# Copying the decode caches from GpSimd's DMA queue instead of SyncE's

**Profile.** One profiled execution on the slowest core, in us unless ns is written; L12 is line 12 of the kernel. 1 busy time (PEld: TensorE's weight loads), 2 busy tenths in 40 slices (PEclk: granted clock), 3 DMA queues, 4 the chain that ended last, 5 costly groups with the idle time before them and its releaser, 6 DMA issues. The chain is left out here.

```text
span 2555.4 us, 36922 instructions
## 1 busy us (share of the span) xinstructions
PE 2128.8 (83%) x11728; PEld 1631.9 (64%) x11729; DVE 1660.5 (65%) x3089; ACT 1114.4 (44%) x2009; POOL 698.8 (27%) x595
## 2 busy tenths in 40 slices
PE   5999999973999984379999929999999999999900
PEld 3788888862777762235555527888888888888700
DVE  2568888875666675248878546856553756457767
ACT  2311111134777780012111126856554767558622
POOL 1025544483111113035656420000000000000066
PEclk7999999996999996689898859999999999999955
DMA  7855555535664455676333146976764858678787
GB/s 256 279 178 181 202 206 202 199 133 183 205 229 137 145 171 180 231 280 239 115 123 124 67 146 231 396 295 252 257 236 174 336 214 316 250 261 303 298 294 250
DMA packets 219922, 560.75 MB, mean 219 GB/s; under 512 B 26639, under 2 KB 40039, under 8 KB 218682
## 3 DMA queue, kind: packets, MB, share of 16 engines
q1 hardware_dynamic: 179598, 439.77, 49.0%
q0 software_dynamic: 25904, 79.17, 8.7%
q10 hardware_dynamic: 14340, 40.78, 4.2%
HBM read 461.18 MB, written 171.04 MB: 247 GB/s over the span
## 5 line engine op out<-in xcount | busy, mean ns | idle before, releaser
L603 DVE SCALAR_TENSOR_TENSOR ARENA<-ARENA,TAPW 128x512 f32<-128x512 f32 (+3 forms) x493 | 316.6, 721 | 0.0
L1842 PE MATMUL OP<-WO,MT 128*128 128x512 f32 x544 | 261.3, 642 | 0.0
L405 POOL TENSOR_TENSOR MS<-SSQ,K 128x1 f32<-128x1 f32 x17 | 164.5, 9676 | 296.1 <-ACT H L459 296.1
L2087 DVE TENSOR_TENSOR GE<-SE,BE 128x256 f32<-128x256 f32 x98 | 36.8, 418 | 273.1 <-PE BE L2129 270.8
L1842 PEld LDWEIGHTS OP<-WO,MT 128*128 128x128 f32 x544 | 112.5, 210 | 138.0 <-issue 137.8
L717 PE MATMUL PJ<-WIN_H,HTH 128*128 128x512 f32 x680 | 172.0, 395 | 14.9 <-ACT HTH L465 11.7
L1998 POOL DMA_INDIRECT XG<-h_rows,IDX x50 | 49.1, 982 | 458.2 <-PE XP L2118 448.7
L1022 ACT ACTIVATE PR<-SBX,NM 128x256 f32<-128x256 f32 (+1 forms) x384 | 171.9, 456 | 1.6 <-PE TB L1109 0.8
L721 PE MATMUL PJ<-WIN_H,HTL 128*128 128x512 f32 x680 | 168.9, 391 | 0.0
L725 PE MATMUL PJ<-WIN_L,HTH 128*128 128x512 f32 x680 | 168.0, 389 | 0.0
L717 PEld LDWEIGHTS PJ<-WIN_H,HTH 128*128 128x128 f32 x680 | 127.2, 189 | 45.7 <-ACT HTH L465 15.9
(11 more groups left out here) (292 smaller groups left out, 4658.2 us busy)
## 6 DMA issues: line engine op xcount, KB each, us to landing
W1E<-in_w_expert_gate SPq DMA_DIRECT2D x64, 1024.0 KB
W3E<-in_w_expert_up SPq DMA_DIRECT2D x64, 1024.0 KB
W2E<-in_w_expert_down SPq DMA_DIRECT2D x64, 1024.0 KB, 11.7
expert_rows<-YE ACTq DMA_DIRECT2D x49, 512.0 KB, 5.7
expert_rows<-NOROWS POOLq DMA_DIRECT2D x3, 5632.0 KB
X<-in_x_prompt SPq DMA_DIRECT2D x32, 512.0 KB
WAD<-in_w_ada SPq DMA_DIRECT2D x16, 1024.0 KB, 5.5
QN<-q_rows SPq DMA_DIRECT2D x48, 256.0 KB, 3.1
```

The lines of the kernel that those rows point to most:

```text
L405: pool.tensor_tensor(MS[:], SSQ[:], const("eps"), ALU.add).then_inc(ms_ready, 1)
L603: ins = nc.vector.scalar_tensor_tensor(out=out, in0=src, scalar=tap, in1=out, op0=ALU.mult, op1=ALU.add)
L1842: mm = nc.tensor.matmul(OP[:, n * 512:(n + 1) * 512], MT[:, k], WO[:, k, n * 512:(n + 1) * 512], start=k == 0, stop=k == KD - 1)
L2087: nc.vector.tensor_tensor(G[:, cols], S[:, cols], BP[:, cols], ALU.mult).then_inc(g_ready, 1)
```

**Starting point.**

| | before |
|---|---|
| median of 3 runs | 2556.86 us (2556.39 to 2560.2) |
| profiled execution | 2556.86 us, span 2555.4 us |
| mean granted TensorE clock | 0.907 of full |
| busy over the span | PE 2128.8, DVE 1660.5, ACT 1114.4, POOL 698.8 us |
| DMA share of queue q1 (SyncE) | 49.0%, 439.77 MB |
| DMA share of queue q0 (POOL) | 8.7%, 79.17 MB |
| copy of K and V rows | 64 issues from SyncE, 1022 to 1024 KB each |

**Computes.**

```python
kext = jnp.concatenate([kbuf, k], axis=1)
vext = jnp.concatenate([vbuf, v], axis=1)
new_k = kext[:, -WIN_MAX:]
new_v = vext[:, -WIN_MAX:]
```

**Change tried.** Who issues the copies, when, and in how many pieces.

SyncE's order loses all 64 copy instructions. POOL issues one copy per sequence for i = 1 to 16, of all 2047 rows (4.19 MB), right after RSTD of tile i; at i = 1 after the three band transfers. The final wait on POOL counts 8 transfers a tensor instead of 32. The same bytes are copied.

```diff
-                def copy_rows(tile, part):
-
-                    if tile:
-                        half, b = divmod(tile - 1, DEC)
-                        first, last = part * (WIN // 4), min((part + 1) * (WIN // 4), WIN - 1)
-                        sp.dma_start(newc[half][b:b + 1, first * DATT:last * DATT], cache[half][b:b + 1, (first + 1) * DATT:(last + 1) * DATT]).then_inc(cache_out[half], 16)
-
                 for i in range(TILES):
...
-                    copy_rows(i, 0)
                     store_qkv(i, 0)
-                    copy_rows(i, 1)
                     store_qkv(i, 1)
                     if i:
                         for c, stretch in finishing(i - 1):
                             store_conv(i - 1, c, stretch)
-                    copy_rows(i, 2)
                     store_qkv(i, 2)
-                    copy_rows(i, 3)
...
-                for part in range(4):
-                    copy_rows(DECT, part)
...
                         for b in range(3):
                             pool.dma_start(dr["band"][b], dr["vec"][:, b * VEC:(b + 1) * VEC].partition_broadcast(P)).then_inc(band_out, 16)
+                    if 1 <= i:
+                        half, b = divmod(i - 1, DEC)
+                        pool.dma_start(newc[half][b:b + 1, 0:(WIN - 1) * DATT], cache[half][b:b + 1, DATT:WIN * DATT]).then_inc(cache_out[half], 16)
...
                 for signal in cache_out:
-                    pool.wait_ge(signal, 16 * 4 * DEC)
+                    pool.wait_ge(signal, 16 * DEC)
```

**Predicted.** TensorE was taken to bound the first stage, with no transfer late. Losses of 11.7 (start), 2.5 (copies 3 to 5) and 27 us (alternate tiles) made 41, added to 2556.9: 2598 us, range 2558 to 2655.

**Outcome.** Run time went up by 2.3%.

The changed kernel takes 2614.86 us (median of 4 runs, 2613.47 to 2617.44) against 2556.62 us; the ratio is 1.0227 with a 95% interval of 1.0209 to 1.0245. It is slower by 58 us, where 41 were forecast.

What follows compares the result with a forecast made beforehand.

Steps and rivals of the forecast that it cites:

- The gain of zero: First stage: no transfer is late today, so taking 64 issues off SyncE gains 0 us.
- POOL's issue costs nothing: One issue a tile on POOL, bounds 0 and 0.87 us, all inside its idle time before MS: 0.
- A piece is one packet of 3 us, and the other queue gets turns by packets: DMA engines: each 65,536-byte piece holds one about 3.0 us; a copy is four, 12 us; queues alternate by packets, not bytes.
- The store of the convolution loses the race and lands 12 us late: Full-width tiles: store ready just behind the copy, lands at 305.4; next convolution 7.5 us late, TensorE feels 5.4.
- Every second tile: Full-width tiles: the store gets through in the next tile, so only copies 6, 8, 10, 12, 14 cost: 27 us.
- the rival "every tile": Loop: every tile is blocked, about 37.1 us instead of 29.5; 88 us in all, 2645 us; chance 0.20.
- Size of one stop: TensorE in a blocked full-width tile: convolution 7.5 us late less 2.1 us of slack, 5.4 us.
- The start: Band transfers and copies 1 and 2 delay SyncE's q store to 129.7; TensorE waits 11.7 us once, bounds 0 and 13.
- Copies 3, 4 and 5: Tiles with narrower convolutions and more idle VectorE time: between 0 and 5.4 us, taken as 2.5 in all.
- the right case: The forecast of alternate tiles blocked, 2575 to 2620 us; chance 0.48.

Runs made afterwards that it cites:

- the small pieces: The changed kernel's copies still from POOL at the same place, but in pieces of 2,848 bytes, two transfers a copy; 2563.1 us, ratio 1.0008 to the kernel before.
- ScalarE's queue: The changed kernel's whole copies issued by ScalarE after it has moved the chunk k, instead of by POOL; 2610.21 us, ratio 1.0187 to the kernel before.
- copies 1 and 2 moved: The changed kernel with copies 1 and 2 issued behind copy 16; 2620.29 us, ratio 1.024 to the kernel before.
- both remedies: The changed kernel with POOL waiting for the convolution's store to land before each copy, and copies 1 and 2 behind copy 16; 2586.79 us, ratio 1.0101.
- the last one: The changed kernel with copies waiting for the convolution's store, and copies 16, 1 and 2 issued after new_conv_prompt's store has landed; 2566.01 us, ratio 1.0021.

**Why the prediction was right, and where its steps missed.**

- **The gain of zero.** Shown: without copies 1.0004. The premise under it was too wide, though. The kernel before has more waits for transfers than the one named: from 60 to 650 us ScalarE waits 15 times, 21.9 us in all, for X loads, 5.8 us for POOL's store of a convolution and 1.2 us for the store of new_conv_prompt. Without the copies its waits for X fell to 5.5 us, and the time stayed.
- **POOL's issue costs nothing.** 0.56 to 0.77 us each, within the bounds, and from tile 1 on POOL stood idle 15 us and more before each MS.
- **A piece is one packet of 3 us, and the other queue gets turns by packets.** Shown by the waves at 251, 254, 257 and 260 us (13 packets with 258.9% of 16 engines' microsecond are 3.2 us each; these windows count a packet by its start, and those of the earlier trace rows too, not by its landing), by the small pieces (1.0008), and by ScalarE's queue (1.0187). "DMA: Bandwidth & Descriptors", section "Queues, rings and completion order", in the Trainium skill says turns go by whole packets: 15 to 15 and 13 to 14 agree. By that rule alone the store of k, ready at an estimated 252.4 (issue and 0.75 us), would have come ahead of the second piece, which started at 254.6; its first packet started at 257.3, behind it, and this measurement decides. The 5 us of q0 alone at 88 to 93 us are of the same kind.
- **The store of the convolution loses the race and lands 12 us late.** The wait of VectorE was forecast at 7.5 us and measured at 7.0 to 8.4 behind copies 6, 8, 10, 12 and 14. The order was even clearer than forecast: the copy was issued ahead of the store of k too, and 1.8 us ahead of that of the convolution instead of 0.6.
- **Every second tile.** This came out, but by luck in one step, which was wrong. I had the copy of the late tile issued after the end of the chain, and the store slipping past it by 0.1 us. In fact MS ran through in 0.59 us, 2.2 us into the chain, and the copy was issued 16 us before the store. No row ahead of the prediction showed MS going through at the start of a chain. The condition of the rival "every tile" (copy still running when the store comes) wasn't met here. With ScalarE's queue it was, and even there, from 286 us on, the waits of the late tiles were too short to stop TensorE.
- **Size of one stop: 5.4 us forecast.** The ten tiles 7 to 16 took 328.0 us, before 294.7 (HTL of tile 6 and of tile 16, in the changed kernel and in the kernel before):

```profile
258.42 1.22 DVE L574 TENSOR_TENSOR HTL<-TP,HTH 128x1024 fp32r<-128x1024 f32 x1 [4.95 <-ACT HTH L455]
...
586.42 1.22 DVE L574 TENSOR_TENSOR HTL<-TP,HTH 128x1024 fp32r<-128x1024 f32 x1 [4.69 <-ACT HTH L455]
```

```profile
237.87 1.23 DVE L584 TENSOR_TENSOR HTL<-TP,HTH 128x1024 fp32r<-128x1024 f32 x1 [3.87 <-ACT HTH L465]
...
532.54 1.23 DVE L584 TENSOR_TENSOR HTL<-TP,HTH 128x1024 fp32r<-128x1024 f32 x1 [3.90 <-ACT HTH L465]
```

  That is 33.3 us more for five stops, 6.7 each. TensorE's wait for H is 5.12 in the tile shown, near the forecast. The missing term is its clock. Two windows of the changed kernel follow (length, busy times of PE, PEld, DVE, ACT and POOL, clock, DMA):

```profile
290.67:292.68 2.01, 2.01 (x10) 2.01 (x11) 0.55 (x1) 0.00 (x1) 0.00 (x0) 0.50 0.44 94
292.68:300.00 7.32, 7.07 (x29) 5.59 (x28) 6.28 (x10) 1.69 (x5) 0.00 (x0) 0.84 0.12 48
```

  After standing 5 us, TensorE turns H at 0.50, the lower of its two levels (1.2 GHz), the eight weight loads take 1.57 us (the row at 290.67) instead of 1.03, and it is at 0.84 on average over the next 7.3 us. That is about 1 us and more a stop which the sum did not have, and it is the step that failed in size.
- **The start: 11.7 us forecast, 14.5 measured** (HTL of tile 2 from 119.94 to 134.56, less the 0.1 us of tile 1). Here is the q store under the band transfers and two copies:

```profile
107.87 0.33 SPq L327 DMA_DIRECT2D q_rows<-ARENA  x1
...
133.03 0.60 ACT L481 ACTIVATE ARENA<-PJ 128x512 f32<-128x512 f32 x1 [19.74 <-DMA q_rows<-ARENA]
```

  The mechanism is the one described, 3.3 us later than forecast (133.0 against 129.7): the copies landed at 120.3 and 132.8, each 4 to 5 us after the 116 and 128 of the forecast, and the loss exceeds even the upper bound of 13.
- **Copies 3, 4 and 5: 2.5 us forecast, 6.0 measured** (2.4 up to tile 3; 3.6 over tiles 5 and 6). I took them by eye between bounds of 0 and 5.4, and it was the weakest term. But by estimate nearly half of the 6.0 is the clock again. Behind the long stop of tile 2 TensorE ran at 0.50 for 3.4 us (134.56 to 138), which costs 1.7, and behind the stop of tile 5 at 0.84 on average for 7.2 us (227.85 to 235), some 1.1. About 3.2 us are the copies' own, inside the bounds: copy 3 by a late q store, copy 4 by a wait of 5.05 us for the store of the convolution.

Together: 14.5 + 6.0 + 33.3 = 53.8 of 55.0 us; the rest lies behind the loop, where VectorE's last long chain takes 36.50 instead of 34.86 us. Each of the three terms was too small, so the forecast named the right case and was 14 us short of the profiled time.

**What to carry to other kernels.**

Before a large copy is given to a second queue, look at the size of its pieces and at which small transfer may be issued behind it: the small one pays for the whole copy, from POOL's queue as from ScalarE's. A copy that nobody waits for belongs behind the last transfer that somebody does wait for, in the same queue if its order already ensures that; the kernel before did this with 1 MB parts, and one 4 MB part behind the X load does as well. When such a copy is moved, the pile moves with it: three of the remedies here (copies 1 and 2 moved, both remedies, and in small the last one) traded one late store for another.

**What the runs showed of the hardware that was not expected.**

- MS, a 128x1 operation of POOL with SBUF inputs, takes 12 us beside VectorE's chain, ending with it, but only if it comes late. In the changed kernel six of them came 1.6 to 2.2 us after the chain's start and took 0.48 to 0.59 us; eight came 5.6 to 7.4 us after and took 4.2 to 13.5 us, to its end. "SBUF — State Buffer", section "Who interferes with whom", in the Trainium skill lets issue order decide who blocks whom; that a whole chain of 29 instructions holds together, and lets one in at its beginning, the rows show and nothing here explains.
- Of two queues the one that is first gets more than turns: two whole pieces, some 6 us, ran before the other got its first packet, 5.7 us after that one's issue. From then on both took turns.
